# Sample attention loop in a new order: joint scores of two sequences, three transpose banks, page numbers eight at a time, value pages on SyncE

## The chip, the cores and the metric

One core of a Trainium2 chip runs the whole kernel. The metric is device time in microseconds (us) for one execution; the profile shows one execution instruction by instruction. Engines are named as in the profile: PE is TensorE, DVE is VectorE, ACT is ScalarE, POOL is GpSimd, SP is SyncE. SP and POOL issue the DMA transfers that this text is about.

## The reference, cut to what matters

One decoder layer for 256 prompt tokens and for 8 sampled sequences of 8 new tokens. Each sampled sequence has 1024 old tokens in a paged cache (8 pages of 128 tokens, found through a page table). For the samples two attentions are computed and later merged:

```python
# native sparse attention (NSA): 8 heads in 2 groups
o_cmp, p_cmp = compressed_attend(q_nsa, cmp_all, ...)   # blocks of 32 tokens -> hidden (gelu) -> one key, one value
sel_idx      = select_blocks(p_cmp, ...)                # top 16 of 17 blocks of 64 tokens
o_sel        = selected_attend(q_rot, sel_all, sel_idx, ...)
o_win        = local_attend(q_rot, win_all, ...)        # last 512 tokens
o_nsa = g0 * o_cmp + g1 * o_sel + g2 * o_win
# differential attention: 4 heads, two softmax maps each
p_diff = softmax(q0 k0) - lam * softmax(q1 k1)
o_diff = rmsnorm(p_diff @ v) * (1 - lambda_init)
```

Then both outputs are projected, merged by gates, projected again, and go through a mixture of 32 experts and a last norm.

## The kernel before, in words

The sampled sequences are handled in pairs: a loop of four turns (three in a hardware loop, the last one written out, because it ends in the branch projections). All operands are float32. A turn needs, from the caches, for each of its two sequences eight pages each of differential keys (256 KB a page), differential values (256 KB), compressed-branch tokens (128 KB) and selected-branch tokens (128 KB), and 512 KB of window state.

Order of PE in a turn (function `turn` in `pe_attention`): `dif_scores(0)` (L559, L561), the keys of the first sequence against its queries; `hidden(0)` and `hidden(1)` (L596), 32 matmuls of 252 columns each that compress keys and values, with the transposes of the selected pages between; transposes of the first sequence's probabilities; the second compression layer (L610, L613); `dif_values(0)` (L578, L580); the compressed scores (L619); window transposes; `join(0)` (L585), which subtracts the second map from the first; the selected scores (L630, L632), the group sums (L634), the window scores (L639, L641); eight transposes of the second sequence's key pages; transposes of the NSA probabilities; `dif_scores(1)`; the NSA values (L663 to L670); transposes of the next turn's first key pages mixed with the second sequence's probabilities; `dif_values(1)`; two transposes of the outputs; `join(1)`; the remaining key transposes; the last transposes.

Every transpose group (L529, at most four 128x128 transposes) writes one of two PSUM banks in turn, bank `n % 2`, and a group may start only when the group two before it has been copied out. Even groups are copied by ACT (L770), odd ones by DVE (`l_evac`). There are 34 groups in a turn (`L_TP`).

The softmax of the differential scores is done once per sequence: the two maps of 8 tokens fill 16 of each head's 32 rows, so each sequence has its own maximum (DVE L859, L861), its own exponential (ACT L783) and its own set of nine transposes.

Between turns: DVE turns the compression pages of the next pair into the layout that `hidden` reads (`turn_pages`, L852), half of the second sequence's pages at the very end of the turn, and `hidden(0)` of the next turn waits for them.

Transfers: SP issues selected pages (L441), window state (L445) and differential keys (L454). POOL issues compression pages (L426) and differential values (L480). Before each page's transfer the issuing engine loads that page's number into a register (`page_of`, L417). Both engines run their list in order, and each transfer whose buffer is still in use waits on a semaphore.

After the loop come the branch products (L1087) of the last turn, the output projection (L1260), routing, and the experts, whose weights are streamed by SP (L1103 first).

Of the kernel before, what the change touches and what calls it, by code (L numbers as in the profile page):

```python
# [17 lines left out]
ALU = mybir.AluOpType  # L18
ACT = mybir.ActivationFunctionType
AX = mybir.AxisListType.X  # L20

# [35 lines left out]
def shape_constants():  # L57
# [23 lines left out]
    dif = np.full((128, NB, NS), NEG)  # L81
    for b in range(NB):
        dif[:, b] = np.where((kb[None] == b) & (kt[None] <= t[:, None]), 0, NEG)
# [4 lines left out]
    own = (row // 32 == col // 32) & (col % 32 < NT)  # L88
    a["c0"] = own & (row % 32 == col % 32)
    a["c1"] = own & (row % 32 == col % 32 + NT)  # L90
# [55 lines left out]
def build(nc, io, const_a, at_a, const_b, at_b):  # L146
    ctx = ExitStack()
    with ctx:
# [69 lines left out]
        osm, onrm, odn = alloc(128), alloc(128), alloc(2, 128)  # L218
# [51 lines left out]
        gate_rows, l_cmp = sem("gate_rows"), sem("l_cmp")  # L270
# [94 lines left out]
        L_TP = 34  # L365
# [8 lines left out]
        l_hid, l_gelu, l_kv, l_kv_out = sem("l_hid"), sem("l_gelu"), sem("l_kv"), sem("l_kv_out")  # L374
        l_cur = sem("l_cur")
        l_sc = sem("l_sc")
        l_nmx, l_exp = sem("l_nmx"), sem("l_exp")
        l_pn, l_grp = sem("l_pn"), sem("l_grp")
        l_pv, l_pv_out = sem("l_pv"), sem("l_pv_out")
        l_on, l_join, l_osq, l_sq, l_var, l_root, l_odn = (sem(n) for n in ("l_on", "l_join", "l_osq", "l_sq", "l_var", "l_root", "l_odn"))  # L380
# [9 lines left out]
        SELW, WINW = PAST + NS, WIN + NS  # L390
        E_SEL, E_WIN, E_CMP = 0, SELW, SELW + WINW
        e_sel, e_win, e_cmp = ebuf[:, 0:SELW], ebuf[:, E_WIN:E_WIN + WINW], ebuf[:, E_CMP:E_CMP + NCC]
        s_sel, s_win = PS[:, 5 * 512:5 * 512 + SELW], PS[:, 3 * 512:3 * 512 + WINW]
        s_cmp = bank(2)[:, 384:384 + NCC]
        s_new = PS[:, 5 * 512 + PAST:5 * 512 + SELW]
        pv_nsa = bank(4)[:, 128:320].rearrange("p (b d) -> p b d", b=3)
        pv_dif = (bank(4)[:, 320:448], bank(2)[:, 0:128])
        joined = bank(3)[:, 0:128]
        ptl = ptb[:, 0:1920].rearrange("p (j r) -> p j r", r=128)
        J_WIN, J_NEW = 8, 12  # L400


        G_SEL, G_WIN, G_KD, G_P = 0, 7, 9, 17
        G_FIRST, G_NEXT = tuple(range(-8, 0)), (21, 22, 26, 28, 29, 30, 31, 32)

        def tail_groups(final):

            return (24, (4, 21), 25) if final else (27, (4, 23), 33)

        def l_out_done(eng, i, n):  # L410

            past(eng, l_out[0], i * (L_TP // 2) + (8 + n) // 2 + 1)
            if n >= -7:
                past(eng, l_out[1], i * (L_TP // 2) + (9 + n) // 2)
# [4 lines left out]
        def cmp_pages(eng, i, b, first=False):  # L419

            cmp_d = io["cache_cmp_kv"][0].rearrange("n p c g d -> n p (c g d)")
            for pg in range(NPAGE):
                page = page_of(eng, i, b, pg)
                if b or not first:
                    eng.wait_ge(cmp_turned, i * 16 + (8 * b - 7 + pg) if not first else pg + 1)
                eng.dma_start(cmp_raw[:, pg],  # L426
                              cmp_d[bass.ds(page, 1)].rearrange("a (k r) n -> (a r) k n", r=4)).then_inc(cmp_in[pg // 4], 16)

        def sync_attention(sp, early):
# [4 lines left out]
            def sel_pages(i, first=False):  # L434
                for b in range(2):
                    for k in range(2):
                        for h in range(4):
                            pg = page_of(sp, i, b, 4 * k + h)
                            if b + k + h == 0 and not first:
                                past(sp, l_pv, i * 3 - 1)  # L440
# [2176 lines left out]
```

## Time and profile before

| | |
|---|---|
| median of 3 runs | 1476.27 us (1475.17 to 1479.1) |
| span of the profiled execution, first to last instruction | 1471.4 us |
| median less that span | 4.9 us |
| PE busy | 1398.4 us, 95% of the span |
| DVE, ACT, POOL busy | 33%, 19%, 7% |
| the four turns, hidden(0) to hidden(0) | 53.06, 53.07, 53.04 us; the last, to its first late branch product, 53.50 us |

No time of the profiled execution other than its span is given; the median less the span is what lies around it. The span is read in three parts: about 252 us of projections and prompt attention, 213 us of the sample loop, and the rest, in which the experts' weights arrive and are multiplied. In the second turn PE is busy 46.72 of 53.07 us. Matmuls overlap at their ends, so the busy time of one is longer than its distance to the next.

### The profile page before, as it was taken

To read this page: it belongs to the slowest core of one execution; us is meant where nothing else is said; L and a number is where in the kernel's file an instruction comes from. 1 tells how busy PE (TensorE), PEld (TensorE's weight loads), DVE (VectorE), ACT (ScalarE), POOL (GpSimd) and SP (SyncE) were. 2 spreads that over 40 slices of the span, in tenths; PEclk is the share of its full clock that TensorE was granted. 3 is DMA by queue.
4 is the path that set the end of the run, shared out by engine and by line. 5 is a ranking of instruction groups with operands and counts; after the bars stand their busy time and mean duration, and the time that the engine had idled before them with its cause. 6 is when DMAs were issued, how large, how long until landed. Compare 5 with 4: busy or idle time off the path is not lost.

```text
span 1471.4 us, 20712 instructions
## 1 busy us (share of the span) xinstructions
PE 1398.4 (95%) x7398; PEld 621.9 (42%) x7398; DVE 483.2 (33%) x1132; ACT 285.1 (19%) x600; POOL 106.4 (7%) x217
## 2 busy tenths in 40 slices
PE   7999999998898999999999999999999999999987
PEld 3446555676674453333333333333333333333322
DVE  1114475555543644221221331331222222213314
ACT  2003344435444030101100110010001011001002
POOL 1000122434300000000000000000000000000000
PEclk9999999999999999999999999999999999999999
DMA  7335676788887759999999999999999999999996
GB/s 265 114 114 180 232 169 222 218 252 252 274 265 252 277 230 427 427 429 428 429 428 428 428 428 428 429 428 429 428 428 428 428 430 428 428 429 428 428 428 256
DMA packets 92800, 509.60 MB, mean 346 GB/s; under 512 B 18986, under 2 KB 37906, under 8 KB 67506
## 3 DMA queue, kind: packets, MB, share of 16 engines
q1 hardware_dynamic: 77522, 481.12, 81.4%
q0 software_dynamic: 15232, 27.89, 5.9%
q8 instruction: 25, 0.41, 0.1%
q14 instruction: 21, 0.17, 0.0%
HBM read 502.38 MB, written 10.62 MB: 349 GB/s over the span
## 4 chain that ended last, share of the span: by engine, by line
PE 78%; DMA 15%; DVE 3%; issue 2%; ACT 2%; SPq 0%; DVEq 0%; ACTq 0%
PE PS L1398 24%; PE PS L1428 11%; DMA arena<-in_w_gate_up 9%; PE PS L1372 6%; PE PS L350 5%; DMA arena<-in_w_down 4%; PE PS L2092 4%; PE PS L596 4%; PE PS L1364 3%; PE PS L529 3%; PE PS L1260 2%; PE PS L1087 2%; PE PS L359 1%; PE PS L1415 1%; PE PS L2068 1%
## 5 line engine op out<-in xcount | busy, mean ns | idle before, releaser
L1398 PE MATMUL PS<-arena 128*64 128x512 f32 x2048 | 456.0, 595 | 13.9 <-DMA arena<-in_w_gate_up 12.9
L1398 PEld LDWEIGHTS PS<-arena 128*64 128x64 f32 x2048 | 141.7, 137 | 294.7 <-issue 263.2
L1428 PE MATMUL PS<-arena 128*64 128x512 f32 x1024 | 226.9, 594 | 2.3 <-DMA arena<-in_w_down 2.2
L1854 DVE TENSOR_SCALAR arena<-PS 128x512 f32<-128x512 f32 x32 | 22.1, 691 | 450.8 <-PE PS L1407 449.8
L1428 PEld LDWEIGHTS PS<-arena 128*64 128x64 f32 x1024 | 71.7, 137 | 150.5 <-issue 144.3
L529 PE MATMUL PS<-arena 128*128 128x128 f32 x496 | 71.6, 281 | 19.4 <-ACT arena L770 11.2
L1372 PE MATMUL PS<-arena 128*128 128x512 f32 (+1 forms) x180 | 84.2, 608 | 0.0
L1364 PE MATMUL PS<-arena 128*128 128x512 f32 (+1 forms) x192 | 79.4, 617 | 4.5 <-ACT arena L1564 3.7
L350 PE MATMUL PS<-arena 128*128 128x512 f32 (+1 forms) x192 | 79.5, 575 | 2.2 <-DMA arena<-in_w_in 2.2
L1221 POOL COPY arena<-arena 96x64 bf16 (+1 forms) x34 | 7.8, 233 | 987.1 <-PE PS L1435 943.1
L1775 DVE TENSOR_TENSOR arena<-PS,arena 128x512 f32<-128x512 f32 x32 | 21.8, 687 | 162.2 <-PE PS L1380 161.2
L1549 ACT ACTIVATE arena<-arena 128x512 f32<-128x512 f32 x32 | 20.1, 629 | 268.2 <-DVE arena L1854 268.2
L529 PEld LDWEIGHTS PS<-arena 128*128 128x128 f32 x496 | 54.1, 141 | 36.1 <-ACT arena L770 13.8
L1556 ACT ACTIVATE arena<-PS 128x512 f32<-128x512 f32 x32 | 19.1, 597 | 250.7 <-PE PS L1415 250.7
L1563 ACT ACTIVATE arena<-PS 64x512 f32<-64x512 f32 x31 | 18.3, 589 | 226.3 <-PE PS L1435 226.3
L2092 PE MATMUL PS<-arena 128*128 128x512 f32 x128 | 59.6, 608 | 0.6 <-ACT arena L2328 0.6
L596 PE MATMUL PS<-arena 128*128 128x252 f32 x256 | 56.8, 378 | 1.8 <-DVE arena L852 1.8
L350 PEld LDWEIGHTS PS<-arena 128*128 128x128 f32 x192 | 37.2, 195 | 44.0 <-issue 42.6
L770 ACT ACTIVATE arena<-PS 128x512 f32<-128x512 f32 (+4 forms) x87 | 45.2, 536 | 51.9 <-PE PS L529 51.7
L1372 PEld LDWEIGHTS PS<-arena 128*128 128x128 f32 (+1 forms) x180 | 31.6, 188 | 46.3 <-issue 46.3
L596 PEld LDWEIGHTS PS<-arena 128*128 128x128 f32 x256 | 47.7, 190 | 7.7 <-DVE arena L852 2.5
L426 POOL DMA_DIRECT2D arena<-in_cache_cmp_kv x64 | 43.9, 685 | 60.7 <-issue 30.3
(292 smaller groups left out, 1294.2 us busy)
## 6 DMA issues: line engine op xcount, KB each, us to landing
arena<-in_w_gate_up SPq DMA_DIRECT2D x128, 2048.0 KB, 20.1
arena<-in_w_down SPq DMA_DIRECT2D x62, 2048.0 KB, 22.1
arena<-in_w_in SPq DMA_DIRECT2D x9, 2048.0 KB, 12.5
arena<-in_cache_diff_k SPq DMA_DIRECT2D x64, 256.0 KB, 5.5
arena<-in_cache_diff_v POOLq DMA_DIRECT2D x64, 256.0 KB, 5.6
arena<-in_cache_cmp_kv POOLq DMA_DIRECT2D x64, 128.0 KB, 4.0
arena<-in_cache_sel_kv SPq DMA_DIRECT2D x64, 128.0 KB, 3.0
arena<-in_state_win_kv SPq DMA_DIRECT2D x8, 512.0 KB, 5.8
```

The lines of the kernel that those rows point to most:

```text
L350: last = nc.tensor.matmul(bank(proj_bank(q, 2 * s + t))[:, 0:w], xnT[:, k, 128 * t:128 * t + 128], chunk_at(j)[:, k, 0:w], start=(k == 0), ...
L426: eng.dma_start(cmp_raw[:, pg], cmp_d[bass.ds(page, 1)].rearrange("a (k r) n -> (a r) k n", r=4)).then_inc(cmp_in[pg // 4], 16)
L529: last = nc.tensor.transpose(bank(n % 2)[0:c, col:col + r], src, order[0:r, 0:r])
L596: last = nc.tensor.matmul(bank(2 + c)[:, 0:4 * NCC], w1[:, c, l, :], cmp_window(c, l), start=(l == 0), stop=(l == CB // 2 - 1))
L770: copy = lambda d, s: nc.scalar.activation(d, s, ACT.Copy)
L1087: last = nc.tensor.matmul(bank(BRANCH_BANK[v] + half)[p:p + r], src[:, k, 128 * t:128 * t + r], w[:, k, 512 * nh:512 * nh + 512], start=(k ...
L1260: last = nc.tensor.matmul(bank(Z_BANK[v])[p:p + r], mT[:, k, 128 * t:128 * t + r], w_out[:, k, 512 * nh:512 * nh + 512], start=(k == 0), s ...
L1364: last = nc.tensor.matmul(out, spread[:, 128 * t:128 * t + ROWS[t]], ypair[:, 512 * h:512 * h + 512], start=True, stop=True)
L1372: last = nc.tensor.matmul(bank(h), pick[0:ROWS[t], t], hn[t][0:ROWS[t], 512 * h:512 * h + 512], start=(t == 0), stop=(t == 2))
L1398: last = nc.tensor.matmul(bank(2 + role + 2 * u)[64 * h:64 * h + 64], hTm[:, k, BS * u:BS * u + BS], gu_w[:, k, D * role + 512 * h:D * rol ...
L1428: last = nc.tensor.matmul(bank(6 + u)[64 * h:64 * h + 64], aT[u][:, c % 4, 64 * (c // 4):64 * (c // 4) + 64], down_w[u][c // 4][:, c % 4, ...
L2092: last = nc.tensor.matmul(bank(7), xnT[:, k, 128 * t:128 * t + 128], chunk_at(j)[:, k], start=(k == 0), stop=(k == KD - 1))
```

## The change

The turn is laid out anew. In words:

- **One differential softmax for two sequences.** The queries of the odd sequence are placed in the other 16 of each head's 32 rows. `dif_scores(0)` starts and `dif_scores(1)` adds to the same PSUM banks; one maximum, one exponential, nine transposes and one `join` serve both. `dif_values(b)` still runs per sequence, and a mask (`lhalf`) takes each half of the rows from its own product.
- **Three banks** (0, 1, 7) for transpose groups, 33 groups, with the engine that copies each one written out (`LOOP_ENGINE`). A group waits for the one three before it.
- **New order.** The second sequence's key transposes stand between the steps of `hidden(0)`; selected, window and probability transposes between the steps of `hidden(1)`.
- **Transfers.** Page numbers are loaded eight at a time and reused; POOL issues only compression pages, in another order around `queries_of`; SP issues the value pages too, in the order keys, values, keys, selected, window, values.
- After the loop, the gates and the halves of the branch weights are loaded earlier, and the branch products use other banks.

```diff
-    a["c0"] = own & (row % 32 == col % 32)
-    a["c1"] = own & (row % 32 == col % 32 + NT)
+    a["c0"] = own & (row % 16 < NT)
+    a["c1"] = own & (row % 16 >= NT)
+    a["half"] = (p[:, None] % 32 // 16 == np.arange(2)[None])
...
-        G_FIRST, G_NEXT = tuple(range(-8, 0)), (21, 22, 26, 28, 29, 30, 31, 32)
+        T_BANK = (0, 1, 7)
+        LOOP_GROUPS = ("kd0", "kd1", "kd2", "kd3", "kd4", "kd5", "kd6", "kd7", "kc", "sel0", "sel1", "sel2", "sel3", "win0", "pd0", "win1", "pd1", "pd2", "vc",
+                       "nk0", "nk1", "ps0", "ps1", "jo", "pw", "pm", "nk2", "nk3", "nk4", "nk5", "nk6", "nk7", "o")
+        LOOP_ENGINE = "ADADADAD" "A" "ADAD" "AADAAD" "ADADDAD" "AADAAAD"
...
-        def page_of(eng, i, b, pg):
-            return eng.value_load(ptab[0:1, bass.ds(i * (2 * NPAGE) + (b * NPAGE + pg), 1)], min_val=0, max_val=NPOOL - 1)
+        def pages_of(engine, i, b):
+            return nc.values_load_multi_w_load_instructions(ptab[0:1, bass.ds(i * (2 * NPAGE) + b * NPAGE, NPAGE)], engines=(engine,),
+                                                            min_val=0, max_val=NPOOL - 1)[1]
...
+        def value_pages(eng, pages, i, b, first=False):
+            for pg, page in enumerate(pages):
+                if pg == 0 and not first:
+                    past(eng, l_pv, i * VALUES + ((PV_D1 if b else PV_D0) - VALUES))
+                eng.dma_start(dv_raw[b][pg], vd_d[bass.ds(page, 1)].rearrange("a p n -> (a p) n")).then_inc(dv_in[2 * b + pg // 4], 16)
...
             with sp.Fori(1, PAIRS_OF_SEQ) as i:
-                dk_pages(i, 0)
-                sel_pages(i)
+                pages = [pages_of(SP, i, b) for b in range(2)]
+                dk_pages(i, 0, pages[0])
+                value_pages(sp, pages[0], i, 0)
+                dk_pages(i, 1, pages[1])
+                sel_pages(i, pages)
                 win_pages(i)
-                dk_pages(i, 1)
+                value_pages(sp, pages[1], i, 1)
...
+            def next_turn(i, last):
+                pages = pages_of(POOL, i, 1)
+                cmp_pages(pool, pages, i, 1, range(4))
+                queries_of(i)
+                cmp_pages(pool, pages, i, 1, range(4, NPAGE))
+                if not last:
+                    cmp_pages(pool, pages_of(POOL, i + 1, 0), i + 1, 0)
...
+                dif_scores(0)
+                pe.wait_ge(cmp_turned, i * 16 + 16)
+                for l in range(CB // 2):
+                    hidden(0, l)
+                    if l % 2:
+                        group(f"kd{l // 2}")
+                l_out_done(pe, i, group_at("kd7", final), final)
+                dif_scores(1)
...
+                between = {0: "sel0", 2: "sel1", 4: "sel2", 6: "sel3", 8: "win0", 9: "pd0", 10: "win1", 11: "pd1", 12: "pd2"}
+                for l in range(CB // 2):
+                    hidden(1, l)
+                    if l in between:
+                        group(between[l])
+                    if l == 1:
+                        compressed_scores()
+                    if l == 7:
+                        group_sums()
...
+                dif_values(0)
...
+                dif_values(1)
+                group("nk0")
+                group("nk1")
+                group("ps0")
+                group("ps1")
...
+                group("pw")
+                group("pm")
+                for pg in range(2, 6):
+                    group(f"nk{pg}")
...
+                nsa_values()
+                group("nk6")
+                group("nk7")
...
+                group("o")
...
+                ev("nk0", "ps0", "pw")
+                group_out(act, i, "jo", final)
+                st(nc.scalar.activation(sqj, osq, ACT.Square, accum_out=lsum[:, 5:6]), l_sq)
                 table(ACT.Sqrt, 2)
                 act.wait_ge(l_var, i + 1)
                 st(nc.scalar.activation(lvar, lvar, ACT.Sqrt), l_root)
+                ev("nk2", "nk3", "nk5", "nk6", "nk7")
```

The last line groups of `pe_attention` above stand in the function `turn`, those with `ev` in ACT's `turn`. Between the hidden steps and `dif_values(0)` stand the selected and the window scores, between the two `dif_values` the matmuls of vc, between ps1 and pw the one join (jo). In the last turn there are no nk groups, and the two halves of the first branch product stand ahead of `nsa_values()` and of `o`. In the names, kd are key pages of the second sequence, nk those of the next turn's first sequence, pd the differential probabilities, ps, pw, pm the NSA probabilities, kc and vc the compressed keys and values, o the outputs.

## Rows read from the trace of the kernel before

**Rows 1.** Busy time by turn: stretch, length, engines' busy time, granted clock, DMA share, GB/s.

```profile
305.02:358.09 53.07, 46.72 (x542) 35.30 (x542) 29.72 (x89) 23.33 (x45) 20.67 (x35) 1.00 0.82 257
411.13:464.63 53.50, 48.51 (x502) 35.48 (x503) 19.69 (x58) 21.09 (x44) 0.65 (x2) 0.97 0.82 269
```

**Rows 2.** Timeline of PE, second turn: start, length, line, count, idle before and releaser.

```profile
308.52 1.04 PE L529 MATMUL PS<-arena 128*128 128x128 f32 x8
309.40 3.56 PE L596 MATMUL PS<-arena 128*128 128x252 f32 x16
312.80 1.04 PE L529 MATMUL PS<-arena 128*128 128x128 f32 x8
...
322.10 0.44 PE L610 MATMUL PS<-arena 128*64 128x126 f32 x4
...
322.92 1.96 PE L578 MATMUL PS<-arena 128*32 128x128 f32 x64
...
325.16 0.33 PE L619 MATMUL PS<-arena 128*64 128x63 f32 x4
...
326.67 1.94 PE L630 MATMUL PS<-arena 128*64 128x512 f32 x8
...
330.14 1.09 PE L529 MATMUL PS<-arena 128*128 128x128 f32 x8
331.56 1.15 PE L529 MATMUL PS<-arena 128*128 128x128 f32 x8 [0.33 <-ACT arena L770]
...
339.21 1.93 PE L559 MATMUL PS<-arena 128*32 128x512 f32 x16
...
341.07 1.07 PE L663 MATMUL PS<-arena 128*32 128x64 f32 x64
...
343.26 1.09 PE L529 MATMUL PS<-arena 128*128 128x128 f32 x8
...
355.11 0.44 PE L529 MATMUL PS<-arena 128*128 128x128 f32 x2 [0.88 <-DVE arena L969]
```

**Rows 3.** Timeline of DVE, second turn.

```profile
331.15 0.23 DVE L923 TENSOR_TENSOR PS<-PS,arena 128x64 f32<-128x64 f32 x1 [0.36 <-DVE arena L919]
...
333.75 0.15 DVE L861 TENSOR_SCALAR arena<-arena 128x1 f32<-128x1 f32 x1
...
347.60 0.29 DVE L945 TENSOR_SCALAR arena<-PS,arena 128x64 f32<-128x64 f32 x1
...
348.57 0.20 DVE L951 COPY arena<-arena 128x64 f32<-128x64 f32 x1
...
351.07 0.51 DVE L738 COPY arena<-PS 64x32 f32 x3
...
352.39 0.69 DVE L723 COPY arena<-PS 128x512 f32<-128x512 f32 x1 [0.45 <-PE PS L529]
...
356.02 2.02 DVE L852 STREAM_TRANSPOSE arena<-arena 128x256 f32<-128x256 f32 x4
```

**Rows 4.** Timeline of ACT, second turn.

```profile
343.22 1.17 ACT L783 ACTIVATE arena<-PS,arena 128x1088 f32<-128x1088 f32 x1 [3.37 <-DVE arena L861]
...
346.59 1.28 ACT L775 ACT_TABLE_LOAD   x1
```

**Rows 5.** Timeline of PE, last turn: first half of branch products.

```profile
456.56 3.60 PE L1087 MATMUL PS<-arena 128*128 128x512 f32 x8
```

**Rows 6.** Timeline of SP: its DMA issues; length from first to last.

```profile
308.49 0.96 SPq L445 DMA_DIRECT2D arena<-in_state_win_kv  x2
343.53 17.63 SPq L441 DMA_DIRECT2D arena<-in_cache_sel_kv  x16
```

**Rows 7.** Line 454, the key pages, over the whole loop: time from issue to landing.

```profile
DMA to landing us min/median/max: 2.9/5.8/10.7
```

**Rows 8.** Busy time in short stretches of the last turn; columns as in Rows 1.

```profile
450.00:452.00 2.00, 1.29 (x9) 1.00 (x9) 0.69 (x1) 0.82 (x3) 0.00 (x0) 1.00 0.66 199
...
454.00:456.00 2.00, 2.00 (x43) 1.62 (x38) 0.35 (x3) 0.00 (x0) 0.00 (x0) 0.50 1.02 401
```

More of the change, by code:

```diff
@@ L421, in cmp_pages @@
+        def cmp_pages(eng, pages, i, b, these=range(NPAGE), first=False):
             cmp_d = io["cache_cmp_kv"][0].rearrange("n p c g d -> n p (c g d)")
-            for pg in range(NPAGE):
-                page = page_of(eng, i, b, pg)
+            for pg in these:
                 if b or not first:
@@ L433, in sync_attention, with sel_pages @@
             kd_d = io["cache_diff_k"][0].rearrange("n p h c d -> n p (h c d)")
-            def sel_pages(i, first=False):
+            def sel_pages(i, pages, first=False):
+                if not first:
+                    past(sp, l_pv, i * VALUES)
                 for b in range(2):
@@ L445, in win_pages, with dk_pages @@
                     sp.dma_start(win_raw[:, b], win_d[bass.ds(2 * i + b, 1)].rearrange("a (s p) n -> p (a s) n", p=128)).then_inc(win_in[b], 16)
-            def dk_pages(i, b, first=False):
-                for pg in range(NPAGE):
-                    page = page_of(sp, i, b, pg)
+            def dk_pages(i, b, pages, first=False):
+                for pg, page in enumerate(pages):
                     if first and b:
@@ L490, in pool_attention @@
             queries_of(0, True)
+            pages = [pages_of(POOL, 0, b) for b in range(2)]
             for n in range(12):
@@ L524, in pe_attention, with group_place, tp @@
         def pe_attention(pe):
-            def tp(i, n, items, order=ident):
-                past(pe, l_out[n % 2], i * (L_TP // 2) + (8 + n) // 2)
+            def group_place(i, n, final=False):
+                e = group_engine(n - 3, final)
+                if not (isinstance(i, int) and i == 0 and n < 3 - NPAGE):
+                    past(pe, l_out[e], groups_out(e, i, n - 3, final))
+                return bank(T_BANK[(NPAGE + n) % 3])
+            def tp(i, name, items, final=False, n=None):
+                place = group_place(i, group_at(name, final) if n is None else n, final)
@@ L527, in tp, with keys @@
                 for src, col in items:
                     r, c = src.shape[0], src.free_size()
-                    last = nc.tensor.transpose(bank(n % 2)[0:c, col:col + r], src, order[0:r, 0:r])
+                    last = nc.tensor.transpose(place[0:c, col:col + r], src, ident[0:r, 0:r])
                 last.then_inc(l_tp, 1)
-            def key_t(i, n, pg, arrivals):
-                if pg % 4 == 0:
-                    pe.wait_ge(dk_in[pg // 4], arrivals)
-                tp(i, n, [(dk_raw[:, pg, 128 * h:128 * h + 128], 128 * h) for h in range(4)])
+            def keys(pg):
+                return [(dk_raw[:, pg, 128 * h:128 * h + 128], 128 * h) for h in range(4)]
@@ L799, in turn @@
+                table(ACT.Gelu_apprx_tanh, 0)
+                ev("kd0", "kd2", "kd4", "kd6")
                 gelu(0)
-                ev(2)
+                table(ACT.Exp, 1)
+                ev("kc", "sel0")
+                exp(3, EXP_DIF, e_key, s_key, lsum[:, 3:4])
+                exp(1, EXP_CMP, pn, s_cmp, lsum[:, 1:2])
+                ev("sel2", "win0", "pd0", "pd1", "pd2")
+                table(ACT.Gelu_apprx_tanh, 0)
                 gelu(1)
-                ev(4, 6)
                 table(ACT.Exp, 1)
-                ev(8)
@@ L935, in turn @@
+                st.own()
+                st(V.scalar_tensor_tensor(onrm, pv_dif[1], lhalf[:, 1:2], onrm, ALU.mult, ALU.add), l_on)
+                ev("nk1", "ps1", "jo", "pm")
+                past(dve, l_exp, i * EXPS + EXP_WIN)
                 gi = gS[:, bass.ds(i, 1), :].rearrange("p a b -> p (a b)")
```

636 lines of the change are left out of this document (303 added, 333 removed).

## The prediction, made before the changed kernel ran

> **What bounds the kernel now.** I read the busy time by turn first, then PE's timeline, then what DVE and ACT did in PE's gaps, then the two issuing engines. A turn of the loop lasts 53.07 us and PE is busy in 46.72 of them, at full clock; DVE has 29.7 and ACT 23.3 us of work [rows 1]. So PE's own order sets the turn, and the reader is to see two kinds of time in it. One is work. The other is handovers: in [rows 2] two transpose groups start at 330.14 and the next pair only at 331.56, although eight transposes take 0.88 (308.52 to 309.40). A bank's way out and back costs about 1.0: 0.25 until the copy starts, 0.6 to 0.7 for the copy [rows 3], 0.06 back. With two banks PE meets it wherever transposes stand together.
>
> The DMA share is 0.82 in a turn [rows 1], but no gap of PE in [rows 2] is put down to a transfer. After the loop the first expert weights are issued only behind the last branch product, so I let a shorter loop move the end by the same time.
>
> **The change, step by step.** I walk one new turn with zero at the start of hidden(0), each piece priced by its distance to the next start in the old timeline [rows 2].
>
> Hidden(0) with the keys. 32 steps are two times 3.40 (309.40 to 312.80); eight key groups at 0.44 add 3.5: 10.3. Three banks and 1.3 us between groups hide every copy. Only the last key group's copy is met bare: 1.0, so 11.3.
>
> Joint scores. dif_scores took 1.86 (339.21 to 341.07). The second call also has the new keys of both, some 0.1 more: 13.3. The second layer's two parts cost 0.82 together (322.10 to 322.92), 0.3 of it here: 13.6.
>
> Hidden(1). 6.8, plus eight groups (3.5), the small pd2 (0.1), the compressed scores (0.3) and the group sums (0.35): 24.65. Beneath it DVE and ACT do the differential maximum and exponential, which used to be met by PE; the exponential takes 1.17 [rows 4].
>
> Scores and values. Selected and window scores with the sums took 3.47 (326.67 to 330.14), so 3.1 without them: 27.8. dif_values is 2.24 (322.92 to 325.16) twice, and the other part of the second layer 0.55: 32.8. Meanwhile DVE masks and takes the selected maximum, 2.75 from 331.15 to 333.90 [rows 3] and 0.35 for two small additions; with 0.25 to start and the exponential's 1.17 and 0.2 this ends at 32.6. The 5.0 us of value products cover it with 0.2 to spare; without that cover PE would wait 4.8.
>
> The tail. nk0, nk1, ps0: 34.1. Then ps1, jo, pw, pm, nk2, nk3, nk4 follow at the pace of banks: 37.4. nk5 needs nk2's bank, and ACT stands in the way: square (0.5), a table load of 1.28 [rows 4], its first use 0.2, the root 0.2, then nk2's copy, done at 39.2. That is a new bare wait of about 1.8. nk5 ends at 39.7, NSA values take 2.19 (341.07 to 343.26): 41.9. DVE mixes the three branches in 1.17 (347.60 to 348.77) [rows 3], so the last group o starts at 43.4; nk6 and nk7 lie beneath.
>
> Back to the top. From the old last transposes to the page turns is 0.91 (355.11 to 356.02) [rows 2, 3]. The copies of the NSA output now stand there too, about 0.55 [rows 3]. The four page turns take 2.0. The next hidden(0) starts at 46.9, and dif_scores(0) is beneath.
>
> So a turn goes from 53.07 to 46.9, by 6.2. Removed work is the smaller part: 124 transposes become 115, nine less at 0.11, and one join of 0.3, together 1.3. The rest, 4.9, is handovers that now lie under matmuls.
>
> The last turn. Without nk groups, pm ends at 35.05. Two halves of the first branch product (3.4 each from a row of 3.60 that overlaps the next [rows 5]) and the NSA values give 44.1; then o with its copies, 1.5: the second branch product starts at 45.6 instead of 53.5, a gain of 7.9. Earlier branch weights and gates are cover for this; the weights now have about 10 us from the end of hidden(1) for their second half.
>
> Entry. Three banks and one copy less on DVE could give 1.7 before the first hidden(0). Against it, the second sequence's keys are now wanted 1 us into that turn instead of 25 us, and stand behind eight value pages in SP's list, 8 times 0.48 [rows 6]: up to 2.4 late. I take zero and keep both ends.
>
> Transfers. The moved value pages make SP issue 50 DMAs a turn instead of 34. A selected page with its own number cost 1.10 (17.63 over 16), a window transfer without one 0.48 [rows 6]; the difference of 0.62 is the load of a number. The new list has 50 issues and 16 loads: 24 + 10 = 34 us under a turn of 46.9. If loading eight together is cheaper, it is less. What waits behind SP: key pages 4 to 7 of the second sequence, free when nk7 is transposed at 42.8 and wanted at 52.9, six us into the next turn. With a landing of 5.8 [rows 7] and an issue of 1.0 they are 3.3 early. Selected pages go out from 43.8 to 51.5 and the first are wanted at about 60, window state next, values last (wanted at 77). On POOL the compression pages have no value pages ahead of them any more and can only be earlier; they are wanted first by the page turns that follow the group sums and the norm, both behind their own releasers. The price of a page's transfer itself I leave unchanged between the two queues.
>
> A rule that bears on this move: the Trainium skill ("DMA: Bandwidth & Descriptors", Queues, rings and completion order) says that each DMA engine takes turns between the queues that have work. By it, value pages on SP's queue stand ahead of later key pages where they used to alternate with them; no row here shows the alternation. It belongs to the first rival below.
>
> **The sum.** Three turn periods at 6.2 are 18.5, the last turn 7.9: 26.4. A walk takes every releaser at its soonest, so I give back 0.5 a turn for handovers missed, 2 in all: 24.4, rounded to 25. Against the profiled span that is 1471.4 to 1446.4; with the 4.9 around it, or from the median of 1476.3, **1451**.
>
> **Rivals.** Late keys (0.15). If the second sequence's key pages land as the slowest did, 10.7 [rows 7], pages 4 to 7 come at 54.5, 1.6 late, in three turns: 5 us back, 1456. For it: keys must travel between two turns, which they never had to. Against: the old turn moved 257 GB/s at a DMA share of 0.82 [rows 1], and in SP's new list nothing stands between these pages and the value pages that went out 8 us before. It would eat the whole gain of a turn only from a landing of 17 us.
>
> Half clock in the tail (0.1). In the last turn the granted clock fell to 0.50 for 454 to 456, the 1.2 GHz level, after PE was busy 1.29 of 2 us [rows 8]; it was 1.00 in the turns before. The new tail has a bare wait of 1.8 and many short ones. If in each turn as much work as one value product, 2.24, runs at half clock, it costs 2.24 more, 9 in four turns: 1460. The Trainium skill ("TensorE: Matmul & The Clock Gate", HAM oscillation) says that gaps between short bursts can cost the clock again in every burst. The last turn agrees with it, the three others, with gaps as long as 0.9, do not.
>
> Nothing but the removed work (0.06). If each new overlap meets a new wait, 1.3 a turn remain, 5 in all: 1471.
>
> SP becomes the bound, slower (0.05). With 16 loads at 0.62, 50 issues fill the old 53 us from 0.86 an issue, and from 0.91 they outweigh the 8 of the last turn. At the old 1.10 an issue the turn is 65: 12 more in each of three, 8 back in the last: about 1504. Against it stands the 0.48 without a load [rows 6]. Another 0.04 I cannot place; I count 0.03 of it as the same and 0.01 as slower.
>
> **How the numbers follow.** The walk as forecast has 0.60, with 1446 to 1456 as its own range. Late keys and half clock also end faster; of the case with only the removed work, half falls within 0.3% (4.4 us, about what a measurement can tell). Faster 0.88, same 0.06, slower 0.06. The range for 8 in 10 runs from 1445, where nothing is given back and the entry gains, to 1463, past the clock's case by what a second short stretch in each turn would add.
>
> **What would show it.** Period of hidden(0) to hidden(0) at 46.9 (46 to 48.5); no wait of dif_scores on an exponential; one wait of PE on ACT's copy of about 1.8 in the tail, and one on DVE of 1 before dif_scores(1); no PE gap put down to diff_k; SP idle a quarter of the turn; 115 transposes a turn. The prediction is wrong if PE waits on transfers at kd0 or kd4, if the clock column falls below 1.00 in the first three turns, or if the exponential of the selected scores ends well after dif_values(1).

## The result and the profile after

| | us |
|---|---|
| before, median of 4 runs | 1476.41 (1475.17 to 1479.1) |
| changed, median of 4 runs | 1465.43 (1465.05 to 1469.56) |
| ratio | 0.9934, 95% interval 0.9916 to 0.9952 |
| span of the profiled execution | 1471.4 before, 1463.3 changed |

The change makes the kernel faster by 0.7%, 11 us where I forecast 25. The time lies 2.4 us above the range. Each execution's time is about 2.0 us (before) or 1.7 us (changed) above its own span. So the traced execution of the kernel before, 1471.4, was some 3 us quicker than that kernel's median, the 4.9 given ahead are not all around the span, and the two spans differ by 8.1 where the medians differ by 11.

First the busy time by turn, with the columns of [rows 1]: the three whole turns from one first hidden layer to the next, then the last turn up to its second branch product.

```profile
249.35:301.91 52.56, 44.95 (x531) 33.88 (x531) 27.08 (x82) 22.41 (x42) 15.11 (x25) 0.97 0.85 234
301.91:351.73 49.82, 43.74 (x530) 32.74 (x531) 27.10 (x82) 22.41 (x42) 11.59 (x20) 1.00 1.02 272
351.73:400.39 48.66, 43.75 (x531) 32.81 (x531) 27.01 (x82) 22.42 (x42) 8.13 (x14) 1.00 1.05 284
400.39:453.88 53.49, 46.60 (x498) 32.98 (x499) 18.57 (x57) 26.31 (x43) 0.10 (x1) 0.94 0.90 261
```

The gain at the second branch product is 464.63 less 453.88, 10.8 us, and it has three parts. The loop starts 2.6 earlier (251.96 before). Three turns take 151.0 instead of 159.2, 8.1 less, where 46.9 each would have given 18.5. The last turn is as long as before (53.50 in [rows 1]), where I had taken 7.9 off. Of the 10.8, 8.1 are left at the end of the spans.

PE's work in a turn fell from 46.72 to 43.7. What else is in the turn is told by the waits of PE from the first hidden layer to the last branch product (who waited for whom, us in total, times, longest), and by the places where they stand in PE's timeline.

```profile
PE PS L576 <- DMA arena<-in_cache_diff_k: 7.8, 5, 4.0
PE PS L1119 <- DMA arena<-in_w_br_diff: 4.9, 1, 4.9
PE PS L590 <- DVE arena L901: 3.8, 4, 1.2
PE PS L576 <- ACT arena L831: 3.7, 3, 1.2
PE PS L635 <- DVE arena L783: 3.2, 4, 0.9
```

```profile
254.47 1.11 PE L576 MATMUL PS<-arena 128*128 128x128 f32 x4 [4.00 <-DMA arena<-in_cache_diff_k]
...
304.56 0.65 PE L576 MATMUL PS<-arena 128*128 128x128 f32 x4 [1.54 <-DMA arena<-in_cache_diff_k]
...
353.79 0.65 PE L576 MATMUL PS<-arena 128*128 128x128 f32 x4 [0.94 <-DMA arena<-in_cache_diff_k]
...
440.93 5.76 PE L1119 MATMUL PS<-arena 128*128 128x512 f32 x8 [4.88 <-DMA arena<-in_w_br_diff]
...
448.85 3.70 PE L1119 MATMUL PS<-arena 128*128 128x512 f32 x8
```

L576 are the transposes, L1119 the branch product. The reader is to see that the two longest entries are transfers, which the kernel before did not have in its turns at all, and that after each of the two long waits PE works at the lower clock for a while: the transposes behind the 4.00 take 1.11 instead of 0.65, the branch product behind the 4.88 takes 5.76 where its other half takes 3.70. The granted clock is 0.50, the 1.2 GHz level, from 254.47 to 256.50.

So the extra 10.3 us of the three turns (151.0 less 3 times 46.9) are 7.8 of key waits, 1.6 of lower clock in the first (0.03 of 52.56), and 0.9 by which PE's busy time of the second and third turn (43.74 and 43.75) is above the 43.31 of turns without such waits, which the experiments below show.

Then the transfers of the second turn: the queues (q1 is SyncE's, q0 GpSimd's) with their packets, MB and time, and the transfers with their median time to landing. First the kernel before (305.02 to 358.09), then the changed one (301.91 to 351.73).

```profile
DMA packets 9247, 13.66 MB, mean 257 GB/s; under 512 B 2591, under 2 KB 5663, under 8 KB 9247
...
q1 hardware_dynamic: 5665, 7.34, 46.0%
q0 software_dynamic: 3582, 6.32, 36.1%
...
arena<-in_cache_diff_k SPq DMA_DIRECT2D x16, 256.0 KB, 6.8
arena<-in_cache_cmp_kv POOLq DMA_DIRECT2D x16, 128.0 KB, 4.0
arena<-in_cache_sel_kv SPq DMA_DIRECT2D x16, 128.0 KB, 3.2
```

```profile
DMA packets 10164, 13.54 MB, mean 272 GB/s; under 512 B 2531, under 2 KB 5603, under 8 KB 10163
...
q1 hardware_dynamic: 7926, 11.47, 81.4%
q0 software_dynamic: 2237, 2.06, 20.7%
...
arena<-in_cache_diff_k SPq DMA_DIRECT2D x16, 256.0 KB, 6.7
arena<-in_cache_sel_kv SPq DMA_DIRECT2D x18, 128.0 KB, 11.2
arena<-in_cache_cmp_kv POOLq DMA_DIRECT2D x17, 128.0 KB, 8.6
```

The bytes are the same, but the DMA time (share times length) went from 0.82 times 53.07, 43.5 us, to 1.02 times 49.82, 50.8 us. The share can pass 1.00: the fullest stretches read 1.10 and 1.11 (the last rows of this text), so a turn at 1.02 leaves the engines little time. Compression and selected pages, which landed in 3 to 4 us, take 9 to 11. The median of the key pages is as before, 6.8 and 6.7, but it mixes two lists. The eight for the first sequence, issued from 325.15 on in the middle of the turn, land in 4.1; there the engines are not full, the share is 0.87 between 320 and 330. The eight for the second sequence, issued from 290.23 on beside value and compression pages, are the ones that PE waits for at the top of the turn. Of the whole loop before, half landed within 5.8 [rows 7]; of these eight:

```profile
DMA to landing us min/median/max: 7.9/10.4/12.5
```

### The profile page after: what moved, and what is told of

It is laid out like the page before. It is cut to its first block, busy times and chain, and to the rows that moved or that the text cites. A ratio compares the mean times of both kernels' runs of the same rounds, so it can differ in the third digit from the quotient of the medians.

```text
span 1463.3 us, 19890 instructions
## 1 busy us (share of the span) xinstructions
PE 1389.1 (95%) x7350; PEld 613.2 (42%) x7350; DVE 473.1 (32%) x1110; ACT 280.8 (19%) x584; POOL 70.5 (5%) x153
## 4 chain that ended last, share of the span: by engine, by line
PE 73%; DMA 20%; DVE 2%; issue 2%; SPq 2%; ACT 2%; ACTq 0%; DVEq 0%
PE PS L1438 24%; DMA arena<-in_w_gate_up 11%; PE PS L1468 11%; PE PS L1412 6%; PE PS L352 5%; DMA arena<-in_w_down 4%; PE PS L2132 4%; PE PS L1404 3%; PE PS L590 3%; PE PS L576 3%; DMA arena<-in_cache_diff_k 2%; PE PS L1300 2%; PE PS L361 1%; SPq L251 1%; PE PS L1455 1%
## 5 line engine op out<-in xcount | busy, mean ns | idle before, releaser
L576 PE MATMUL PS<-arena 128*128 128x128 f32 (+1 forms) x456 | 66.9, 278 | 12.9 <-DMA arena<-in_cache_diff_k 7.8
L590 PE MATMUL PS<-arena 128*128 128x252 f32 x256 | 69.8, 386 | 3.8 <-DVE arena L901 3.8
L576 PEld LDWEIGHTS PS<-arena 128*128 128x128 f32 (+1 forms) x456 | 53.6, 142 | 26.1 <-issue 10.8
L831 ACT ACTIVATE arena<-PS 128x512 f32<-128x512 f32 (+2 forms) x75 | 40.9, 561 | 85.7 <-PE PS L576 78.6
L352 PEld LDWEIGHTS PS<-arena 128*128 128x128 f32 x192 | 36.8, 193 | 43.5 <-issue 42.1
L1412 PEld LDWEIGHTS PS<-arena 128*128 128x128 f32 (+1 forms) x180 | 31.6, 188 | 46.3 <-issue 46.3
L590 PEld LDWEIGHTS PS<-arena 128*128 128x128 f32 x256 | 42.9, 193 | 10.9 <-DVE arena L901 7.4
```

The lines of the kernel that those rows point to most:

```text
L352: last = nc.tensor.matmul(bank(proj_bank(q, 2 * s + t))[:, 0:w], xnT[:, k, 128 * t:128 * t + 128], chunk_at(j)[:, k, 0:w], start=(k == 0), ...
L576: last = nc.tensor.transpose(place[0:c, col:col + r], src, ident[0:r, 0:r])
L590: last = nc.tensor.matmul(hidden_at[c], w1[:, c, l, :], cmp_window(c, l), start=(l == 0), stop=(l == CB // 2 - 1))
L831: copy = lambda d, s: nc.scalar.activation(d, s, ACT.Copy)
L1412: last = nc.tensor.matmul(bank(h), pick[0:ROWS[t], t], hn[t][0:ROWS[t], 512 * h:512 * h + 512], start=(t == 0), stop=(t == 2))
```

## The experiments

All are the changed kernel with the edit shown, except the eighth; `...` in an edit stands for lines left out. Ratios are to the kernel before on the same chip. Executions of one kernel lie 1.4 to 11.7 us apart, and each kernel was traced in one of them, so whole times are compared by their intervals, and turns and waits by the traces. The first four texts have a theory and a rival each. After them I held theory A, that the DMA engines have become short of time, so that what is issued last lands late, whichever transfer that is, and theory B, that only the place of the compression pages, which now travel beside the key pages, delays the keys. The next four texts blame SyncE's queue for the shortage of theory A; the two on fewer bytes state it without that.

**Compression pages later.** GpSimd holds the next pair's pages until the last key group of the turn is transposed (the same wait ahead of the loop).

```
...
                 if not last:
+                    past(pool, l_tp, i * L_TP + (NPAGE + group_at("kd7") + 1))
                     cmp_pages(pool, pages_of(POOL, i + 1, 0), i + 1, 0)
```

> Only GpSimd's compression pages of the next pair are held back, until the second sequence's last key transpose (kd7) of the turn. Theory: the second sequence's key pages are late at the top of a turn because these compression pages travel at the same moment and the DMA engines then move 205 to 270 GB/s instead of 350 to 390. It expects key pages to land in 6 to 8 us instead of 9 to 12, the waits on diff_k in turns two and three (2.5 and 1.4 us) to go, the first one (4.0) to shrink by 1 to 3, and the time to fall by 5 to 7 us, to about 1459 to 1460. Rival: keys are late because their buffers come free late and SP issues them in order; then the waits and the time stay (within 1.5 us).

Measured: 1470.11 us, ratio 0.9948 (0.9926 to 0.997). This cannot be told from the changed kernel's 0.9934. From the second turn on no key wait is left, but the first is 4.51, DVE now waits for compression pages, 8.5 us in five waits, and PE for DVE; the turns are 54.6, 48.2 and 50.5, together 2.3 longer than in the changed kernel. The wait moved, and nothing was won.

**Keys first.** At the entry the second sequence's key pages are issued ahead of the first value pages.

```
-            sp.wait_ge(pv_full, len(STAGES))
-            value_pages(sp, pages[0], 0, 0, True)
             dk_pages(0, 1, pages[1], True)
+            sp.wait_ge(pv_full, len(STAGES))
+            value_pages(sp, pages[0], 0, 0, True)
```

> Only the entry of the loop: SP issues the second sequence's first eight key pages ahead of the first eight value pages. Theory: the first wait on diff_k (4.0 us, with a stretch at half clock behind it) is the place of the keys behind 2.1 MB of values in SP's list. It expects the wait to fall to 0.5 or less and the time by 4 to 5 us, to 1460 to 1461. Rival: the traffic as a whole is too much for that moment, whatever its order; then the wait keeps 2 us or more or moves to a later transfer, and the time falls by less than 2.5.

Measured: 1460.53 us, ratio 0.9883 (0.9855 to 0.9911). The first turn takes 46.90, the walk's time to a tenth. The next one takes 52.80, with a key wait of 3.01 and the lower clock behind it: half of the gain was handed on. In the traced execution, the slowest of its four (1463.35), the last turn lost the rest: PE waits 7.85 for the branch weights there instead of 4.88, that turn takes 57.1, and the second branch product starts at 454.84, no earlier than in the changed kernel.

**Gates later.** In the last turn the load of the first gates (1 MB) goes behind both halves of the branch weights.

```
...
-                    past(sp, l_tp, NPAGE + (PAIRS_OF_SEQ - 1) * L_TP + group_at("kd7", True) + 1)
-                    load(sp, "gates0", gsig[0:ROWS[0], 0], gate_pre[0:ROWS[0], 0:2 * D])
...
             past(sp, l_sc, PAIRS_OF_SEQ * SCORES)
+            load(sp, "gates0", gsig[0:ROWS[0], 0], gate_pre[0:ROWS[0], 0:2 * D])
```

> Only the end of the loop: the load of the first gate tile (1 MB) moves behind both halves of the branch weights. Theory: the wait of the first branch product on w_br_diff (4.9 us, then half clock) comes from the megabyte of gates that travels ahead of the weights. It expects the wait to fall to 0 to 1.5 and the time by 5 to 6 us, to about 1460. Rival: the second halves themselves take their 11 us because the DMA engines move only 230 GB/s for such rows; then the wait keeps 3 us or more and the time falls by less than 2.

Measured: 1460.84 us, ratio 0.9893 (0.9868 to 0.9918). The branch product in PE's timeline:

```profile
439.37 3.70 PE L1119 MATMUL PS<-arena 128*128 128x512 f32 x8 [1.14 <-DMA arena<-in_w_br_diff]
```

The wait fell from 4.88 to 1.14, the clock stayed up, and the last turn (402.57 to 450.25) takes 47.68 instead of 53.49. The three turns' key waits stayed (7.9 us), with more of the lower clock behind them: the turns take 154.1 instead of 151.0. The traced execution is again the slowest of its four (1464.92).

**All three.** The three edits together.

> The three edits together. Theory: they are three separate waits on transfers, so the gains add, 14 to 18 us, to 1448 to 1452, which is the time that the walk of the turn gave. Rival: the transfers are short of bandwidth in all, so that what one edit wins another loses; then 1456 to 1461.

Measured: 1462.37 us, ratio 0.9908 (0.9881 to 0.9935). This is above both forecasts, and the interval overlaps that of the changed kernel. No key wait is left in the loop, the last turn takes 47.6, and the turns are 51.3, 51.6 and 52.6. DVE's waits between 249 and 405 say why:

```profile
DVE arena L903 <- DMA arena<-in_cache_cmp_kv: 17.2, 8, 3.8
```

None of the orders tried so far makes every page land in time. That is where theory A came from. In its first form, it blamed the queue: value pages cost the DMA engines more on SyncE's.

**Value pages back on GpSimd.**

```
...
-                value_pages(sp, pages[0], i, 0)
...
-                value_pages(sp, pages[1], i, 1)
...
                 cmp_pages(pool, pages, i, 1, range(4, NPAGE))
+                value_pages(pool, pages_of(POOL, i, 0), i, 0)
+                value_pages(pool, pages, i, 1)
...
```

> The changed kernel with one part undone: the sixteen value pages of a turn are issued by GpSimd again, behind the compression pages, and SyncE keeps keys, selected and window pages; the walk, the page numbers by eight and the order of the compression pages stay. Theory A (value pages on SyncE's queue cost the DMA engines more than the same bytes on GpSimd's): the DMA time of a turn goes back from about 51 us to about 44, the selected pages land in 3 to 5 us instead of 11, TensorE's waits on key pages (7.8 us in the three turns) fall to 1 us or less, the turns to 47 to 48 us, and the time to 1454 to 1458 us. Theory B (only the place of the compression pages beside the keys matters): the compression pages still go out beside the keys, so the DMA time and 5 us or more of key waits stay, and the time is 1463 to 1467 us.

Measured: 1463.31 us, ratio 0.9912 (0.9886 to 0.9937), which cannot be told from the changed kernel's 0.9934. Its three turns:

```profile
250.03:302.30 52.27, 45.42 (x531) 34.00 (x531) 27.07 (x82) 22.39 (x42) 24.58 (x43) 0.97 0.79 238
302.30:354.09 51.79, 45.43 (x531) 33.98 (x531) 27.07 (x82) 22.50 (x42) 20.55 (x36) 0.97 0.91 264
354.09:402.88 48.79, 43.95 (x530) 32.63 (x530) 27.04 (x82) 22.50 (x42) 20.22 (x35) 1.00 0.94 284
```

In the second, DMA time is 0.91 times 51.79, 47.1 us: half of the rise is gone. The key waits there shrank to 0.25, but the selected pages, issued last, landed in 12.9, and PE waited 2.51 for them:

```profile
321.52 0.66 PE L573 MATMUL PS<-arena 128*128 128x128 f32 x4 [2.51 <-DMA arena<-in_cache_sel_kv]
```

The time is theory B's, the key waits (4.0 in all) and the DMA time are neither's. So theory A failed in its first form: the queue is only a part.

**One number at a time.** Each page number is loaded just ahead of its issue.

```
...
+                    return eng.value_load(ptab[0:1, bass.ds(i * (2 * NPAGE) + (b * NPAGE + pg), 1)], min_val=0, max_val=NPOOL - 1)
...
```

> The changed kernel with one part undone: every page number is loaded by itself just ahead of its issue, as before the change, for all lists on both queues; value pages stay with SyncE. Worked out from the rows: sixteen selected pages took 17.63 us to issue with a load each and take 8.31 us without, so a load costs SyncE about 0.6 us; 48 of them add 28 us, and some 27 us of issues and their waits make 54 to 56 us a turn. If that sum is right, SyncE becomes the bound: turns of 53 to 56 us and 1475 to 1485 us, no gain left. If SyncE has room, as the rival says, the time stays at 1463 to 1468 us.

Measured: 1519.63 us, ratio 1.0307 (1.0286 to 1.0328). SyncE's timeline between 295 and 335, then the changed kernel's lines for the same two lists of the same pair:

```profile
295.97 8.37 SPq L472 DMA_DIRECT2D arena<-in_cache_diff_v  x8
305.26 9.57 SPq L500 DMA_DIRECT2D arena<-in_cache_diff_k  x8
```

```profile
285.41 4.57 SPq L464 DMA_DIRECT2D arena<-in_cache_diff_v  x8
290.23 8.38 SPq L491 DMA_DIRECT2D arena<-in_cache_diff_k  x8
```

Eight value pages take 8.37 instead of 4.57, about 0.47 for a number; the turns are 60.1 and 61.4, and the branch weights come 14.6 late. SyncE is the bound here: between 295.97 and 357.58 its trace shows no wait for another engine, where in the changed kernel SyncE waits 9.7 us in the second turn. My sum of 54 to 56 us was near for the lists themselves, which fill 53.4 of these 61.6 us; the 8.2 between the lists were not in it. With the value pages on SyncE, loading eight numbers at once is what keeps SyncE from setting the turn. The Trainium skill ("DMA: Bandwidth & Descriptors", Latency and other measured facts) gives some 600 ns as the floor of such a load. Here the measurement decides: this pair of rows puts a load with the register work around it at 0.47, and in the kernel before the load itself takes 0.27 in the median (line 417 on SyncE, 0.26 to 0.68).

**Value pages back, gates later.** Two of the edits above together.

> Value pages back on GpSimd as in the run beside it, and the load of the first gates issued behind the branch weights of the last turn instead of ahead of them. Theory A: both gains are kept, since the DMA engines have time again: turns of 47 to 48 us, last turn 47 to 48 us, time 1447 to 1452 us. Theory B: the last turn gains 6 us and the key waits stay, as when the gates' load alone was moved: 1459 to 1463 us.

Measured: 1458.73 us, ratio 0.9896 (0.9878 to 0.9913). The last turn is 47.4; the turns are 52.1, 51.5 and 47.8, as in the run with the value pages alone. The queue does not buy the turns back.

**The queue, in the kernel before.** The order of SyncE's list and the numbers by eight come with it.

```
+                pages = [pages_of(mybir.EngineType.SP, i, b) for b in range(2)]
+                dk_pages(i, 0, pages[0])
+                values_in(sp, pages[0], i, 0)
...
+                sel_pages(i, pages)
                 win_pages(i)
...
+                values_in(sp, pages[1], i, 1)
+                dk_pages(i, 1, pages[1])
...
```

> The kernel before with the queue part of the change alone: its value pages are issued by SyncE, with the page numbers for SyncE loaded eight at a time, in the order keys, values, selected, window, values, keys; the walk and the compression pages stay as before. Theory A: the DMA time of a turn of 53 us goes from 43.6 us to about 50, the selected pages land later than the 2.9 to 3.2 us of before, and the time is that of before or up to 8 us above it (1475 to 1484 us). Theory B: the DMA time stays at about 44 us a turn and the time at 1475 to 1478 us.

Measured: 1479.28 us, ratio 1.0016 (1.0 to 1.0032). The second turn and its queues:

```profile
306.75:359.80 53.05, 46.73 (x543) 35.31 (x543) 29.97 (x89) 23.34 (x45) 11.74 (x19) 1.00 0.94 264
```

```profile
q1 hardware_dynamic: 8495, 12.06, 78.7%
q0 software_dynamic: 2110, 1.93, 15.2%
```

DMA time is 0.94 times 53.05, 49.9 us, for 14.00 MB (43.5 for 13.66 before): the move costs some 6 us of DMA time a turn, of which 1 goes with the 0.34 MB more, and the kernel 0.3% at most. The second and third turn, 53.05 and 53.02, have room for it. The first has not: it takes 56.44 instead of 53.06, and DVE waits 6.36 us there for compression pages.

**Fewer bytes.** Two kernels leave out part of the pages from the second pair on, with all issues and waits in place: one loads 8 of 128 rows of each value page, the other 8 of 128 rows of each compression page, so their results use stale rows.

```
+                r = 128 if first else 8
+                eng.dma_start(dv_raw[b][pg][0:r], vd_d[bass.ds(page, 1), 0:r].rearrange("a p n -> (a p) n")).then_inc(dv_in[2 * b + pg // 4], 16)
```

> The changed kernel with 8 of the 128 rows of each value page loaded in the second to fourth turn's pages (the rest of the buffer keeps the first pair's values): the same issues and waits, 3.9 MB less for each of the three later pairs. The compression pages still go out beside the key pages. Theory A, now in this form: the transfers of a turn, 13.6 MB, need nearly all of a 47 us turn, 2 MB of them at some 210 GB/s while compression pages run and the rest at 350, so that what is issued last lands late whatever it is; with a good quarter of the bytes gone the key waits of the second and third turn vanish (0.5 us or less in a turn), the turns come to 47 us, and the time to 1456 to 1460 us (the first turn's pages are whole, so its 4 us wait may stay). Theory B (compression pages beside keys): the waits of 2.5 us and 1.4 us in the second and third turn stay, and 1462 to 1466 us.

> The changed kernel with 8 of the 128 rows of each compression page loaded from the second pair on: the same issues and waits, 2 MB less a turn, all of them on GpSimd's queue. Theory A: 11.6 MB at about 350 GB/s take 33 us of the turn, so no wait on a page is left, not in the first turn either: turns of 47 us, 1451 to 1456 us. Theory B gives the same for the key waits; what tells the two apart is the run beside it, and how much DMA time a turn loses here: 2 MB at the rate of the rest would be 6 us, at 210 GB/s with what runs beside them 10 us or more.

Measured: 1453.84 us (1453.14 and 1454.55) and 1459.42 us (1455.24 and 1463.6), ratios 0.9848 (0.9808 to 0.9887) and 0.9886 (0.9841 to 0.9931). The second and third turn, fewer value rows first:

```profile
302.30:349.19 46.89, 43.31 (x530) 32.91 (x530) 27.00 (x82) 22.41 (x42) 11.52 (x20) 1.00 0.82 214
349.19:396.08 46.89, 43.31 (x530) 32.97 (x530) 27.03 (x82) 22.41 (x42) 8.14 (x14) 1.00 0.70 200
```

```profile
300.97:347.88 46.91, 43.31 (x531) 32.91 (x531) 27.06 (x82) 22.41 (x42) 8.81 (x20) 1.00 0.77 248
347.88:394.75 46.87, 43.32 (x530) 32.97 (x530) 27.03 (x82) 22.40 (x42) 6.21 (x14) 1.00 0.74 247
```

All four turns are the walk's 46.9, without a wait on a page. In the first kernel the compression pages still travel beside the keys, and these land in 4.4 (median) instead of 10.4:

```profile
DMA to landing us min/median/max: 3.1/4.4/6.4
```

So theory B falls, and theory A in its wider form stands. What the two kernels do not tell apart is a shortage over the whole turn and a jam at its top: both also thin out the traffic around 290 to 312, and in the middle of the changed kernel's turn the engines had time left. The first turn's wait stayed in both (2.85 and 2.42). Fewer value rows beat its expectation because the branch weights came sooner too (a wait of 1.20); the two executions with fewer compression rows lie 8.4 apart, and the traced one, 1455.24, is inside the forecast although it still waits 2.42 for keys and 3.10 for the branch weights, so why the median missed it is open.

Not all bytes cost the same. In the second turn 1.9 MB of compression pages less saved 50.8 less 36.1 (0.77 times 46.91), 14.7 us of DMA time; 3.5 MB of value pages less saved 50.8 less 38.5 (0.82 times 46.89), 12.3 us.

**The two orders together.** Keys first and gates later, without the later compression pages.

> Two orders of issue changed, nothing else: the first pair's key pages ahead of its value pages, and the first gates' load behind the branch weights of the last turn. Each alone gave 5 to 6 us. If they add, 1454 to 1456 us with a first turn of 47 us and a last turn of 48 us; Theory A expects part of the first gain to be handed to the second turn (52.8 us there when it stood alone), which the sum already holds.

Measured: 1455.36 us, ratio 0.9861 (0.9835 to 0.9886): 1.4% under the kernel before, the lowest ratio here of a kernel that loads everything, though its interval overlaps that of keys first, of gates later, and of value pages back with gates later.

```profile
249.24:296.18 46.94, 43.32 (x531) 32.95 (x531) 27.09 (x82) 22.39 (x42) 14.81 (x25) 1.00 0.95 257
296.18:348.90 52.72, 45.20 (x531) 34.18 (x531) 27.07 (x82) 22.39 (x42) 11.56 (x20) 0.97 0.98 264
348.90:396.77 47.87, 43.52 (x530) 32.90 (x530) 27.01 (x82) 22.39 (x42) 8.09 (x14) 1.00 1.05 279
396.77:444.34 47.57, 44.54 (x498) 32.19 (x499) 18.55 (x57) 23.23 (x40) 0.10 (x1) 1.00 0.98 299
```

The two gains add within their intervals, and the second turn still pays 3.90 for keys.

**Half of the value pages on GpSimd.** As before it, with the second sequence's value pages on GpSimd behind the compression pages.

> As the run beside it, with the value pages of the pair's second sequence back on GpSimd's queue (8 of the 16 pages of a turn). If half of the 6 us of DMA time that the value pages cost on SyncE's queue comes back, the DMA share of a turn falls by 0.05 and the second and third turn lose 1 to 3 us: 1449 to 1454 us. If the order of the issues is what matters, 1454 to 1458 us as beside it.

Measured: 1473.84 us, ratio 0.9982 (0.9969 to 0.9996): above both forecasts, by 16 us and more. SyncE's timeline, then GpSimd's, then PE's:

```profile
279.83 5.02 SPq L464 DMA_DIRECT2D arena<-in_cache_diff_v  x7
285.10 8.15 SPq L491 DMA_DIRECT2D arena<-in_cache_diff_k  x8
293.50 20.18 SPq L477 DMA_DIRECT2D arena<-in_cache_sel_kv  x16
```

```profile
282.88 4.65 POOL L464 DMA_DIRECT2D arena<-in_cache_diff_v  x8 [0.62 <-PE PS L653]
```

```profile
305.40 1.11 PE L576 MATMUL PS<-arena 128*128 128x128 f32 x4 [8.26 <-DMA arena<-in_cache_diff_k]
```

The changed kernel sends these value pages behind keys, selected and window pages, at 314.47. Here they go out the moment their buffer is free, 2 MB beside the keys, and these land in 17.6 (median) instead of 11.3 in the run beside it. The DMA share of the second turn fell to 0.87, but mostly because the turn grew to 58.1 us: the DMA time is 50.5 us, against 51.7 (0.98 times 52.72) beside it. What was won there was lost by the order. The rule of the Trainium skill that the prediction cites ("DMA: Bandwidth & Descriptors", Queues, rings and completion order), that DMA engines take turns between queues with work, agrees with these rows: keys issued at 285.10 are held up by pages of the other queue. The turns themselves are not seen in them.

## Why the prediction was right in its sign and wrong in its size

**The walk was right.** Hidden(0) with the keys, joint scores, hidden(1), scores and values, the tail and back to the top came to 46.9; with transfers out of the way four turns took 46.87 to 46.91. The pieces fit too, so this is no luck: in the third turn with fewer value rows the joint scores start at 11.4 (11.3 said), hidden(1) at 13.8 (13.6), the values end at 33.2 (32.8), the NSA values at 41.9 (41.9), and o starts at 43.4 (43.4). Only the split into work and gaps, taken from the total afterwards, was not right: PE's busy time fell by 3.4 (46.72 to 43.31) where removed work was to be 1.3, and the gaps by 2.8 where 4.9 was said. The wait on ACT's copy in the tail, forecast at 1.8, is 1.25 in each turn; dif_scores(1) waits 0.8 on DVE, forecast at 1. SyncE was not the bound: it waited 41.6 us in 151, near the forecast quarter.

**Transfers: the step that failed.** I carried the landing times of a turn of 53 us into one of 47, and left the price of a page's transfer itself unchanged between the queues. The sum that is missing could be made from [rows 1]: 0.82 times 53.07 is 43.5 us of DMA time, 0.93 of a turn of 46.9 at the old price. With the 6.4 us that the move to SyncE adds (49.9 less 43.5, from the eighth run) it is 49.9, 1.06 of it, where stretches with full engines read 1.10. The turn I forecast had hardly any room for its own pages, and that they were 3.3 us early held only for a landing of 5.8; with the measured 10.4 the same sum has them 1.3 late. The rival Late keys named the place and took 1.6 a turn from the slowest landing of [rows 7], 10.7; key waits, with the lower clock and the longer busy time behind them, took 3.4 a turn, 10.3 in three. Its bound was also mis-added: 1.6 late at 10.7 makes a whole gain of 6.2 lost at a landing of 15.3, not 17. The entry had the bound of 2.4 for the same pages; the wait was 4.0, while the loop itself started 2.6 earlier, past the 1.7 that I had as its best.

**The last turn: the second failure, of cover.** I forecast 45.6 to the second branch product and noted that the branch weights had about 10 us for their second half. The gates' load ahead of them and the value pages in the same stretch took that time: 4.88 of wait, and 2.06 more for a half product at the lower clock. With the gates behind the weights the last turn takes 47.6, so a gain of 5.9 was there, 2.0 less than the walk had it, of which 1.0 is still a wait on these weights.

**The sum, remade.** Entry 2.6, three turns of 6.2 and a last turn of 5.9 would be 27 us; the forecast of 25 was sound for PE alone. The transfers took 10.3 of it in the turns and 5.9 in the last turn, so 10.8 were left at the second branch product and 8.1 at the end of the span. The last 2.7 were lost behind the loop. Half of them, 1.35, are sixteen matmuls ahead of the experts, in the kernel before and in the changed one:

```profile
543.75 2.02 PE L1299 MATMUL PS<-arena 128*128 128x128 f32 x16 [0.70 <-DVE arena L1730]
533.44 3.37 PE L1339 MATMUL PS<-arena 128*128 128x128 f32 x16 [0.70 <-DVE arena L1770]
```

The granted clock around them is 1.00 before (539 to 555) and 0.89 in the changed kernel (530 to 546). In all fourteen traces of this text they go with what follows: where they take 2.02, in five traces, the second branch product is 1006.8 to 1007.6 us from the end of the span; where they take 3.01 to 3.76, in nine, it is 1009.2 to 1013.1. With one trace of a kernel it stays open whether an edit or chance decides this.

Half clock in the tail did not come: in the three turns the lower clock stood behind the long wait on keys, not in the tail. The compression pages' order was never undone alone, so its share is open.

## What to carry to other kernels

When a loop is made shorter, divide the DMA time that it has now (share times length) by the new length before any landing time is carried over; near 1.00 the landing times grew here, and the waits went to whatever was issued last. Then the order of issue is worth as much as the work saved: here moving one 1 MB load behind the one that is wanted first took 5.8 us off the last turn, and a queue of its own for 2 MB cost 18 (1455.36 to 1473.84). An experiment that takes bytes away and keeps every issue and wait shows what the transfers cost, and whether one suspected neighbour is to blame.

## What the runs showed of the hardware

The same value pages took about 6 us more of DMA time a turn from SyncE's queue in the kernel before (49.9 against 43.5, for 0.34 MB more and in another order), and 3.7 more in the changed one (50.8 against 47.1). Compression pages cost 7.7 us of DMA time a MB (14.7 over 1.9), value pages 3.5 (12.3 over 3.5), each with what it does to the transfers beside it, and from one turn each. In the changed kernel the engines were as full with compression and selected pages under way as just behind them, and moved much less:

```profile
297.00:312.00 15.00, 10.97 (x70) 7.65 (x71) 5.22 (x15) 4.23 (x7) 2.69 (x4) 1.00 1.11 242
312.00:321.00 9.00, 8.21 (x74) 5.59 (x73) 3.06 (x5) 4.21 (x8) 0.00 (x0) 1.00 1.10 344
```

The compression pages make the difference there, not the selected ones: with 8 of 128 rows of the former, the stretch from 296 to 311, with the same sixteen selected pages, moved 239 GB/s at a share of 0.81.
